# Paged attention of the samples: all scores in the first 16 steps, one softmax for eight samples, values in eight late steps from two buffers

## The chip, the cores and the metric

The kernel runs on one core of a Trainium2 chip. A core has a matrix engine (TensorE, PE in the rows, with its weight loads as PEld), a vector engine (DVE), a scalar engine (ACT), GpSimd (POOL) and a sync engine (SP), which here issues nearly all DMAs. Each engine takes its instructions in the order of its own program, and the engines meet only at semaphores. The metric is the device time of one execution in microseconds; lower is better.

## What is computed

One inference step of a hybrid decoder layer, for a prompt of 1024 tokens and for eight samples of four tokens each. The change touches one part of it, the forgetting attention ("fox", four heads of 64). The prompt attends to itself, causally. Each sample attends to 2048 past tokens, which lie in 16 pages of 128 tokens scattered over a pool, and to its own four new tokens:

```python
fox_past = (cache_k[l][page_table].reshape(dec_b, past, FOX_HEADS, HEAD_DIM),
            cache_v[l][page_table].reshape(dec_b, past, FOX_HEADS, HEAD_DIM),
            cache_logf[l][page_table].reshape(dec_b, past, FOX_HEADS))

def fox_attend(q, cq, qpos, k_all, v_all, c_allT):
    s = jnp.einsum('bqhd,bkhd->bhqk', q, k_all) * (HEAD_DIM ** -0.5)
    s = s + jnp.swapaxes(cq, 1, 2)[..., None] - c_allT[:, :, None, :]
    mask = jnp.arange(k_all.shape[1])[None, :] <= qpos[:, None]
    p = jax.nn.softmax(jnp.where(mask, s, -jnp.inf), axis=-1)
    return jnp.einsum('bhqk,bkhd->bqhd', p, v_all)
```

Here `cq` and `c_allT` are running sums of the log forget values. A page of keys or of values is 128 x 256 numbers of 32 bits, 128 KB; there are 128 pages of keys and 128 of values.

## The kernel before

The layer is a sequence of blocks: projections, gated linear attention with convolution and pooling, `fox` (line 1018), the output projection, the mixture of experts. At the end of a block all engines meet, so a later end of `fox` moves all that follows.

`fox` begins with a prologue: PE spreads the prompt's running sums over the partitions with eight matmuls (line 1322, copied out by ACT, line 1149), then makes the sums over pages (lines 1326 to 1336) from which DVE builds the samples' bias (line 1212). Then comes a loop of 32 steps (`LAST` is 38 with its run-out). A step n does two things at once:

- one tile of the prompt: 128 queries of one head against all keys up to them. Tile i (0 to 7, four heads each) has i+1 blocks of 128 keys. PE: scores (line 1381), two steps later transposes of the probabilities (line 1412) and the product with the values (line 1433). DVE: forget terms (line 1277), mask (1281), maximum (1283, 1287), and at last the division (1303, 1308). ACT: the exponential (1182) and copies out of PSUM (1175, 1165).
- a quad of the samples: four pages of keys of one sample. PE turns them (line 1394), ACT and DVE copy them out (1159, 1291), one step later PE multiplies them with the queries (1423), ACT copies the scores out (1178), another step later PE turns these (1370) and DVE adds the bias into the sample's score tile `S` (1257).

Four quads make a sample. `sample_at(n, phase)` puts the rest of a sample into the five steps after its last quad: column maxima (1263), their maximum over the partitions through a PE transpose and a matmul (1354, 1243, 1245, 1359), subtraction (1249) and exponential (1187), column sums (1297, 1443), the product with the sixteen pages of values (1445, 1449), the copy to `orow` (1313), the gathering of the four column groups (1348), and the division into `mixT` (1231, 1235). With this comes a rule for PSUM bank 7, which all these share: the turn of the scores (1370) waits until the sample's small steps have been read.

The order of the DMAs is written out by hand in SP's program. `load_k(b)` reads each page's number into a register (line 1106), waits at the head of a quad until the quad four before it has been turned (`k_tr`), and issues the page (line 1109) into one of four places of `kpg`. `load_v(b)` uses the same registers again, waits until the values of the sample before have been used (`s_pv`), and issues sixteen pages (line 1116) into the only value buffer, `vpg`. The order is keys 0, keys 1, values 0, keys 2, values 1, and so on:

```python
pages.append(e.value_load(m.pages[0:1, k:k + 1], min_val=0, max_val=POOLPG - 1))
if g == 0 and b:
    e.wait_ge(k_tr, NQ * b + j - 3)
e.dma_start(kpg[:, j, g, :].unsqueeze(1),
            m.cache_k[0, ds(pages[k], 1)].rearrange("a t h d -> t a (h d)")).then_inc(k_in[j], 16)
```

Of the kernel before, what the change touches and what calls it, by code (L numbers as in the profile page):

```python
# [21 lines left out]
P = 128  # L22
# [995 lines left out]
def fox(nc, m):  # L1018
# [10 lines left out]
    NQ = NPG // QG  # L1029
    F4 = slice(FROW, FROW + H)  # L1030
    with ctx:
# [5 lines left out]
        vpg = sb("vpg", [P, NPG, W])  # L1037
        kT = sb("kT", [P, 2, 2, QG * PAGE])
# [3 lines left out]
        cdiag = sb("cdiag", [NS, NS, H])  # L1042
        cq = sb("cq", [P, DEC_B, DEC_L, H])
        bias = sb("bias", [P, DEC_B, NPG, DEC_L, H])
        snew = sb("snew", [NS, DEC_B, DEC_L, H])
# [3 lines left out]
        S = sb("S_fox", [P, 2, NPG + 1, CG])  # L1049
        cmax, csum = sb("cmax", [P, R]), sb("csum", [P, R])  # L1050
        rmax, maxdiag = sb("rmax", [R, 1]), sb("maxdiag", [R, R])
        sinv, orow = sb("sinv", [P, R]), sb("orow", [P, W])
        nmax, rsum, rinv, pmax = sb("nmax", [P, 4]), sb("rsum", [P, 4]), sb("rinv", [P, 4]), sb("pmax", [P, 4])
        ot = sb("ot", [P, 2, P])
# [3 lines left out]
        b_q, b_s = ps[:, 7, 0:PAGE], ps[:, 7, PAGE:2 * PAGE]  # L1058
        b_max, b_bc = ps[0:R, 7, 256:384], ps[:, 7, 384:400]
        b_pv, b_sum, b_ot = ps[:, 7, 0:W], ps[:, 7, 400:400 + R], ps[:, 7, 416:416 + 2 * R]  # L1060
# [6 lines left out]
        k_in, v_in = [sem(f"k_in{i}") for i in range(4)], sem("v_in")  # L1067
        k_tr, k_o0, k_o1 = sem("k_tr"), sem("k_o0"), sem("k_o1")
        s_q, s_qo, s_qt, s_ev, s_max, s_row, s_shift, s_exp, s_col, s_pv, s_div, s_small, s_out = (
            sem("samp_" + n) for n in ("q", "qo", "qt", "ev", "max", "row", "shift", "exp", "col", "pv", "div", "small", "out"))  # L1070
# [3 lines left out]
        assert N == DEC_B * NQ  # L1074
        LAST = N + 6
# [13 lines left out]
        def sample_at(n, phase):  # L1089


            b, rest = divmod(n - NQ - 1 - phase, NQ)
            return b if rest == 0 and 0 <= b < DEC_B else None

        with nc.Block() as block:

            @block.sync
            def _(e):

                pages = []  # L1100

                def load_k(b):
                    for j in range(NQ):
                        for g in range(QG):
                            k = b * NPG + QG * j + g
                            pages.append(e.value_load(m.pages[0:1, k:k + 1], min_val=0, max_val=POOLPG - 1))
                            if g == 0 and b:
                                e.wait_ge(k_tr, NQ * b + j - 3)
                            e.dma_start(kpg[:, j, g, :].unsqueeze(1),
                                        m.cache_k[0, ds(pages[k], 1)].rearrange("a t h d -> t a (h d)")).then_inc(k_in[j], 16)  # L1110
# [12 lines left out]
                load_v(DEC_B - 1)  # L1123

            @block.gpsimd
            def _(e):
                e.indirect_dma_start(out=lfp[:], out_offset=None,
                                     in_=m.cache_logf[0].rearrange("n t h -> n (t h)"),
                                     in_offset=bass.IndirectOffsetOnAxis(ap=m.pages_col[:, 0:1], axis=0)).then_inc(lf_in, 16)
                e.memset(S[:], 0.0)  # L1130
                e.memset(qbd[:], 0.0)
                e.drain()
                e.memset(S[:, :, :, 0:R], NEG)
                e.drain()
                for g in range(QG):
                    e.tensor_copy(quarters[CG * g:CG * g + CG, :], m.ident[CG * g:CG * g + CG, CG * g:CG * g + R])
                    e.drain()
# [5 lines left out]
                e.drain().then_inc(qbd_ready, 1)  # L1143

            @block.scalar
            def _(e):
                for n in range(2 * H):
                    e.wait_ge(ck_mm, n + 1)
                    e.copy(ck[:, n // 2, n % 2 * 512:n % 2 * 512 + 512], ps[:, n % 4, :]).then_inc(ck_out, 1)

                for n in range(2):
                    e.activation(m.mixT[:, 4 + n, :], m.Z[:, ZCB + n, :], ACT.Silu, bias=m.ln_b[:, n:n + 1])
                for n in range(LAST):
                    if n < N:

                        e.wait_ge(k_tr, n + 1)
                        if n >= 2:
                            e.wait_ge(s_q, n - 1)
                        e.copy(kT[:, n % 2, 0, :], ps[:, 5, :]).then_inc(k_o0, 1)  # L1159
# [16 lines left out]
                    if 1 <= n <= N:  # L1176
                        e.wait_ge(s_q, n)
                        e.copy(srow[:, (n - 1) % 2, :], b_q).then_inc(s_qo, 1)
# [5 lines left out]
                    b = sample_at(n, 2)  # L1184
                    if b is not None:
                        e.wait_ge(s_shift, b + 1)
                        e.activation(S[:, b % 2, :, 0:R], S[:, b % 2, :, 0:R], ACT.Exp).then_inc(s_exp, 1)

            @block.vector
            def _(e):  # L1190
# [14 lines left out]
                e.tensor_tensor(cdiag[:], m.ident[0:NS, 0:NS].unsqueeze(2).broadcast_to([NS, NS, H]),  # L1205
# [4 lines left out]
                e.drain()  # L1210
                for h in range(H):
                    e.tensor_tensor(bias[:, :, :, :, h], cq[:, :, :, h].unsqueeze(2).broadcast_to([P, DEC_B, NPG, DEC_L]),
                                    ps[:, 6, h * P:(h + 1) * P].rearrange("p (b g) -> p b g", g=NPG).unsqueeze(3).broadcast_to([P, DEC_B, NPG, DEC_L]),
                                    ALU.subtract)
                rows = snew[:].rearrange("p b l h -> p (b l) h")
                e.tensor_tensor(rows, ps[0:NS, 5, P:2 * P].rearrange("p (t h) -> p t h", h=H),
                                cq[0:NS].rearrange("p b l h -> p (b l) h"), ALU.add)
                e.drain()
                e.tensor_tensor(rows, rows, cnew[:].unsqueeze(1).broadcast_to([NS, NS, H]), ALU.subtract)
                e.drain()  # L1220
                e.tensor_tensor(rows, rows, nneg[:].unsqueeze(2).broadcast_to([NS, NS, H]), ALU.add)
                e.drain().then_inc(page_sums, 1)
                e.wait_ge(qbd_ready, 1)
                e.wait_ge(ck_out, 2 * H)
                def sample_steps(n):

                    b = sample_at(n, 4)
                    if b is not None:

                        e.wait_ge(s_small, 3 * b + 3)  # L1230
                        e.reciprocal(sinv[:], b_sum)
                        e.drain()
                        for h in range(H):
                            o, c = HD * (h % 2), h // 2
                            mm = e.tensor_tensor(m.mixT[o:o + HD, 2 + c, SEQ + DEC_L * b:SEQ + DEC_L * b + DEC_L],
                                                 b_ot[o:o + HD, R * c:R * c + R].rearrange("p (q h) -> p h q", h=H)[:, h, :],
                                                 sinv[o:o + HD, :].rearrange("p (q h) -> p h q", h=H)[:, h, :], ALU.mult)
                        mm.then_inc(s_out, 1)
                    b = sample_at(n, 1)
                    if b is not None:  # L1240

                        e.wait_ge(s_small, 3 * b + 1)
                        e.tensor_reduce(rmax[:], b_max, AX.X, ALU.max)
                        e.drain()
                        e.tensor_scalar(maxdiag[:], m.ident[0:R, 0:R], rmax[:], None, ALU.mult).then_inc(s_row, 1)
                    b = sample_at(n, 2)
                    if b is not None:
                        e.wait_ge(s_small, 3 * b + 2)
                        e.tensor_tensor(S[:, b % 2, :, 0:R], S[:, b % 2, :, 0:R], b_bc.unsqueeze(1).broadcast_to([P, NPG + 1, R]),
                                        ALU.subtract).then_inc(s_shift, 1)  # L1250
                    if 2 <= n < N + 2:

                        b, j = (n - 2) // NQ, (n - 2) % NQ
                        e.wait_ge(s_qt, n - 1)
                        if j == 0 and b >= 2:
                            e.wait_ge(s_pv, b - 1)
                        e.tensor_tensor(S[:, b % 2, QG * j:QG * j + QG, 0:R], b_s.rearrange("p (g r) -> p g r", r=CG)[:, :, 0:R],
                                        bias[:, b, QG * j:QG * j + QG].rearrange("p g l h -> p g (l h)"), ALU.add).then_inc(s_ev, 1)
                    b = sample_at(n, 0)
# [968 lines left out]
```

## Time and profile before

| | us |
|---|---|
| median of 3 runs (1424.22 to 1431.37) | 1425.82 |
| the profiled execution | 1428.05 |
| its span, first to last instruction | 1426.3 |
| `fox`, first instruction to last write of `mixT` | 470.4 to 771.0 |
| of it the loop, from the first score matmul | 494.8 to 771.0 |

The profile shows one execution. Busy time is given by engine; PE's is modelled and is no measure of how much work it does. The granted clock is that of PE, 1.0 for 2.4 GHz and 0.5 for 1.2 GHz; over the whole span its mean is 0.865. A suffix q (SPq, DVEq) means the engine's sequencer: waiting or issuing.

### The profile page before, as it was taken

What the parts mean: (1) busy time and instruction counts of PE and PEld (TensorE: products, weight loads), DVE (VectorE), ACT (ScalarE), POOL (GpSimd) and SP (SyncE); (2) the same over time, 40 slices, a digit from 0 to 9 for tenths busy, and PEclk for the clock granted to TensorE, in tenths of its full rate; (3) what the DMA queues carried; (4) which work ended last, traced back from release to release, by engine and by line L of the source; (5) the groups of instructions that cost most, each with busy time, mean ns of one, the idle gap of its engine ahead of it and who ended that gap; (6) DMA issues with size and microseconds to landing.
All of it is one profiled execution on the core that took longest, in us unless ns stands there. A gap on an engine that the chain in (4) does not pass through costs nothing. (4 is left out here: it accounts for less than half of the span.)

```text
span 1426.3 us, 20136 instructions
## 1 busy us (share of the span) xinstructions
PE 1164.4 (82%) x6633; PEld 954.6 (67%) x6633; DVE 870.0 (61%) x1294; ACT 576.7 (40%) x858; POOL 207.8 (15%) x217
## 2 busy tenths in 40 slices
PE   0799998697366688888984999787999889899992
PEld 0679998594243365566662999755877678688881
DVE  0740699385877454455442423466989779799990
ACT  2221221224412232223332201215878668688880
POOL 3121222002500100000000000001124122233211
PEclk9999999798595577788775998878999899999996
DMA  5301111001100255444225402376996899777425
GB/s 148 93 30 44 46 45 45 23 26 27 32 1 18 70 151 158 127 128 120 86 60 176 138 1 89 148 304 240 391 386 206 320 339 365 267 236 244 123 31 151
DMA packets 92074, 200.84 MB, mean 141 GB/s; under 512 B 17675, under 2 KB 75376, under 8 KB 85756
## 3 DMA queue, kind: packets, MB, share of 16 engines
q1 hardware_dynamic: 81228, 164.51, 32.6%
q0 software_dynamic: 8064, 29.04, 8.1%
q10 hardware_dynamic: 2704, 6.29, 1.3%
q8 instruction: 44, 0.72, 0.2%
q14 instruction: 34, 0.28, 0.1%
HBM read 175.69 MB, written 28.74 MB: 143 GB/s over the span
## 5 line engine op out<-in xcount | busy, mean ns | idle before, releaser
L2012 DVE TENSOR_TENSOR w_lo<-raw_gu,w_hi 128x1024 fp32r<-128x1024 f32 x176 | 205.7, 1220 | 57.0 <-ACT w_hi L1845 54.4
L1845 ACT CAST w_hi<-raw_gu 128x1024 fp32r (+1 forms) x176 | 179.6, 1053 | 47.0 <-PE ps L2079 38.8
L2079 PE MATMUL ps<-w_hi,hg_hi 128*128 128x512 f32 x352 | 143.3, 407 | 11.2 <-DVE w_lo L2012 8.7
L2079 PE MATMUL ps<-w_lo,hg_hi 128*128 128x512 f32 x352 | 140.4, 399 | 0.0
L2079 PE MATMUL ps<-w_hi,hg_lo 128*128 128x512 f32 x352 | 140.2, 398 | 0.0
L199 PE MATMUL ps<-hT_hi,wz_hi 128*128 128x352 f32 x384 | 127.7, 332 | 0.0
L199 PE MATMUL ps<-hT_lo,wz_hi 128*128 128x352 f32 x384 | 124.5, 324 | 0.0
L199 PE MATMUL ps<-hT_hi,wz_lo 128*128 128x352 f32 x384 | 124.3, 324 | 0.0
L2012 DVE TENSOR_TENSOR w_lo<-raw_d,w_hi 128x1024 fp32r<-128x1024 f32 x88 | 104.9, 1223 | 5.2 <-ACT w_hi L1845 2.7
L1845 ACT CAST w_hi<-raw_d 128x1024 fp32r (+1 forms) x88 | 90.9, 1053 | 20.2 <-PE ps L2079 20.2
L199 PE MATMUL ps<-wo_hi,mix_hi 128*128 128x256 f32 (+1 forms) x288 | 83.7, 291 | 14.4 <-DVE mix_lo L1550 14.4
L460 DVE SCALAR_TENSOR_TENSOR Z<-Z,tapT 128x1023 f32<-128x1023 f32 (+29 forms) x60 | 89.9, 1540 | 2.3
L380 ACT COPY Z<-ps 128x352 f32<-128x352 f32 x48 | 21.7, 452 | 169.5 <-PE ps L199 169.5
L2079 PEld LDWEIGHTS ps<-w_hi,hg_hi 128*128 128x128 f32 x352 | 68.4, 194 | 26.6 <-DVE w_lo L2012 10.1
L199 PE MATMUL ps<-wo_lo,mix_hi 128*128 128x256 f32 (+1 forms) x288 | 83.4, 290 | 0.0
L199 PE MATMUL ps<-wo_hi,mix_lo 128*128 128x256 f32 (+1 forms) x288 | 82.9, 288 | 0.0
L2079 PEld LDWEIGHTS ps<-w_hi,hg_lo 128*128 128x128 f32 x352 | 68.0, 193 | 14.6
L2079 PEld LDWEIGHTS ps<-w_lo,hg_hi 128*128 128x128 f32 x352 | 68.6, 195 | 13.6
L1159 ACT COPY kT<-ps 128x512 f32<-128x512 f32 x32 | 18.7, 586 | 145.3 <-PE ps L1394 145.3
L199 PEld LDWEIGHTS ps<-hT_hi,wz_hi 128*128 128x128 f32 x384 | 72.7, 189 | 1.4 <-issue 0.2
L199 PEld LDWEIGHTS ps<-hT_lo,wz_hi 128*128 128x128 f32 x384 | 72.5, 189 | 1.4 <-issue 0.2
L2079 PE MATMUL ps<-w_hi,he_hi 128*128 128x512 f32 x176 | 69.5, 395 | 4.4 <-DVE he_lo L2031 3.2
(425 smaller groups left out, 2440.6 us busy)
## 6 DMA issues: line engine op xcount, KB each, us to landing
raw_gu<-in_exp_w_gate SPq DMA_DIRECT2D x16, 2048.0 KB, 9.2
raw_gu<-in_exp_w_up SPq DMA_DIRECT2D x16, 2048.0 KB, 9.5
raw_d<-in_exp_w_down SPq DMA_DIRECT2D x16, 2048.0 KB, 14.4
kpg<-in_cache_k SPq DMA_DIRECT2D x128, 128.0 KB, 2.1
vpg<-in_cache_v SPq DMA_DIRECT2D x128, 128.0 KB, 2.4
wz<-in_w_in SPq DMA_DIRECT2D x16, 512.0 KB, 4.1
wo<-in_w_out SPq DMA_DIRECT2D x4, 1024.0 KB, 8.4
x<-in_x_prompt SPq DMA_DIRECT2D x8, 512.0 KB, 10.6
```

Source lines behind the costliest of these rows:

```text
L199: i = e.matmul(out, a, b, start=(k == n == 0), stop=(k == len(pairs) - 1 and n == 2))
L380: e.copy(m.Z[:, z, cols(n % NCH)], ps_z[:, n % 4, 0:CH]).then_inc(z_out, 1)
L460: e.scalar_tensor_tensor(out=y[:, c, lag:SEQ], in0=u[:, c, 0:SEQ - lag], scalar=tapT[:, c, k:k + 1], in1=y[:, c, lag:SEQ], op0=ALU.mult, o ...
L1159: e.copy(kT[:, n % 2, 0, :], ps[:, 5, :]).then_inc(k_o0, 1)
L1845: e.copy(to, raw).then_inc(hi_done, 1)
L2012: e.tensor_tensor(w_lo[:, slot_, :], raw, w_hi[:, slot_, :].bitcast(F32), ALU.subtract).then_inc(lo_done, 1)
L2079: i = e.matmul(out, a, b[:, w, cols], start=(first and n == 0), stop=(last and n == 2))
```

## The change

The loop keeps its 32 prompt steps, and its run-out becomes three steps. The samples' work is spread in another way:

- Steps 0 to 15 (`HALF` = 16) do two quads each: quads 2n and 2n+1 are turned, multiplied, turned back and added. `S` now has room for all eight samples, and the bias is written into it in the prologue, so that the scores are added in place.
- Then one softmax for the eight samples together: maxima at step 16, their maximum over the partitions at 17, the subtraction at 18, the exponential at 19, the sums at 20 and 21. DVE and ACT do each in two instructions, of four samples each.
- The values of the samples follow at steps 20, 21, 23, 24, 26, 27, 29 and 30. There are two value buffers: `vpg`, and the four places of `kpg`, free once the last quad has been turned. ACT makes the copy to `orow`; the division of all samples is made once, at step 32.
- SP's order: keys of quads 0 to 7, values 0, keys of quads 8 to 31, values 1 to 7. Each page, of keys or values, reads its own number. Values 1 wait for the last turned quad, values b (from 2 on) for the product b-2 in the same buffer.
- In the prologue the eight spreading matmuls come as four, the first page sums, and four more; `page_sums` reaches 3 one DVE instruction after the bias, and the first key transpose waits for it, the first score doesn't. GpSimd clears the larger `S` after it has written the queries.
- Small tiles (`cmax`, `csum`, `maxdiag`, `sinv`, `orow`, `cdiag`, `snew`) move into space of tiles that are no longer read.

```diff
+        HALF = NK // 2
-        LAST = N + 6
+        LAST = N + 3
+        MAX_AT, BEST_AT, SHIFT_AT, EXP_AT, SUM_AT = HALF, HALF + 1, HALF + 2, HALF + 3, HALF + 4
+        PV_AT = [HALF + 4 + 3 * (b // 2) + b % 2 for b in range(DEC_B)]
+        OT_AT = [max(n + 1, SUM_AT + 2) for n in PV_AT]
 ...
+                def page(k):
+                    return e.value_load(m.pages[0:1, k:k + 1], min_val=0, max_val=POOLPG - 1)
+                def load_k(q):
+                    for g in range(QG):
+                        at = page(QG * q + g)
+                        if g == 0 and q >= 4:
+                            e.wait_ge(k_tr, q - 3)
+                        e.dma_start(kpg[:, q % 4, g, :].unsqueeze(1),
+                                    m.cache_k[0, ds(at, 1)].rearrange("a t h d -> t a (h d)")).then_inc(k_in[q % 4], 16)
                 def load_v(b):
-                    if b:
-                        e.wait_ge(s_pv, b)
                     for g in range(NPG):
-                        e.dma_start(vpg[:, g, :].unsqueeze(1),
-                                    m.cache_v[0, ds(pages[b * NPG + g], 1)].rearrange("a t h d -> t a (h d)")).then_inc(v_in, 16)
+                        at = page(NPG * b + g)
+                        if g == 0 and b == 1:
+                            e.wait_ge(k_tr, NK)
+                        if g == 0 and b >= 2:
+                            e.wait_ge(s_pv, b - 1)
+                        e.dma_start(vbuf[b % 2][:, g, :].unsqueeze(1),
+                                    m.cache_v[0, ds(at, 1)].rearrange("a t h d -> t a (h d)")).then_inc(v_in[b % 2], 16)
-                load_k(0)
+                for q in range(8):
+                    load_k(q)
+                load_v(0)
+                for q in range(8, NK):
+                    load_k(q)
                 for b in range(1, DEC_B):
-                    load_k(b)
-                    load_v(b - 1)
-                load_v(DEC_B - 1)
+                    load_v(b)
 ...
+                def values(b):
+                    e.wait_ge(s_exp, b // HB + 1)
+                    e.wait_ge(v_in[b % 2], 16 * NPG * (b // 2 + 1))
 ...
+                        if n == HALF:
+                            e.wait_ge(s_ev, NK)
 ...
+                    if n < HALF:
+                        turn_keys(a)
+                        if n:
+                            scores(a - 1)
+                    if n == BEST_AT:
+                        e.wait_ge(s_red, 1)
+                        e.transpose(b_max, cmax.rearrange("p b r -> p (b r)"), m.ident[:]).then_inc(s_small, 1)
 ...
+                    if n < HALF:
+                        if n:
+                            turn_rows(a - 1)
+                        turn_keys(a + 1)
+                        scores(a)
+                    for b in ot_of(n):
+                        gather_groups(b)
 ...
+                    if n < HALF:
+                        turn_rows(a)
+                    if n == HALF - 1:
+                        scores(NK - 1)
+                        turn_rows(NK - 1)
+                    for b in pv_of(n):
+                        values(b)
```

## Rows read from the trace of the kernel before

**Rows 1.** Windows view: prologue, steps 0 to 15, later steps, run-out; columns as headed.

```profile
core 0: us, PE busy (x) PEld busy (x) DVE busy (x) ACT busy (x) POOL busy (x), PEclk, DMA share, GB/s
470.00:494.80 24.80, 17.73 (x32) 7.75 (x32) 7.84 (x22) 6.82 (x10) 4.89 (x12) 0.50 0.32 96
494.80:593.00 98.20, 84.68 (x605) 58.87 (x605) 49.25 (x150) 29.72 (x86) 0.00 (x0) 0.70 0.50 148
593.00:744.00 151.00, 128.22 (x925) 91.34 (x925) 74.09 (x191) 44.59 (x106) 0.00 (x0) 0.81 0.34 101
755.60:770.90 15.30, 11.16 (x61) 7.17 (x60) 3.20 (x13) 1.38 (x4) 0.00 (x0) 0.50 0.32 97
```

**Rows 2.** Waits of the loop, 494 to 771: total us, times, longest.

```profile
PE ps L1370 <- DVE mixT L1235: 18.4, 7, 4.0
...
PE ps L1370 <- DVE maxdiag L1245: 5.8, 7, 1.2
...
PE ps L1394 <- DMA kpg<-in_cache_k: 3.2, 1, 3.2
```

**Rows 3.** Waits of SP's own queue, 470 to 772, same columns.

```profile
SPq L1116 <- PE ps L1449: 65.5, 6, 32.0
SPq L1109 <- PE ps L1394: 17.6, 6, 8.2
```

**Rows 4.** Timeline of SP: start, us from first to last issue, count.

```profile
471.41 17.34 SPq L1109 DMA_DIRECT2D kpg<-in_cache_k  x16
...
523.68 16.83 SPq L1109 DMA_DIRECT2D kpg<-in_cache_k  x16
...
636.33 7.74 SPq L1116 DMA_DIRECT2D vpg<-in_cache_v  x16
```

**Rows 5.** Lines 1106, 1109 and 1116: ns least/median/most, first and last start.

```profile
L1106 SPq TENSOR_LOAD <-pages x128: 262/268/483, 470.4 to 702.3; - x128
...
L1109 SPq DMA_DIRECT2D kpg<-in_cache_k x128: 337/338/965, 471.4 to 703.1; - x128
...
DMA to landing us min/median/max: 1.9/2.1/3.3
...
L1116 SPq DMA_DIRECT2D vpg<-in_cache_v x128: 332/381/1118, 514.6 to 760.0; - x128
```

**Rows 6.** Timeline of the prologue and the first step: start, us, what, idle before.

```profile
470.42 13.99 PE L1322 MATMUL ps<-CF,ident 4*128 4x512 f32 x16 [11.81 <-PEq L667]
...
485.36 0.16 DVE L1200 COPY page_carry<-ps 128x4 f32<-128x4 f32 x1 [9.10 <-PE ps L1328]
...
494.81 0.79 PE L1381 MATMUL ps<-Z 64*128 64x128 f32 x2 [5.18 <-DVEq L1222]
...
495.54 1.97 PE L1394 MATMUL ps<-ident,kpg 128*128 128x128 f32 x8
...
497.68 14.63 SPq L1109 DMA_DIRECT2D kpg<-in_cache_k  x14
```

**Rows 7.** Timeline of late steps, PE at 2.4 GHz.

```profile
669.95 1.93 PE L1449 MATMUL ps<-vpg,S_fox 128*32 128x256 f32 x32
...
702.44 1.98 PE L1381 MATMUL ps<-Z 64*128 64x512 f32 x4
...
707.52 1.77 PE L1433 MATMUL ps<-V,Z 128*128 128x64 f32 x14
```

**Rows 8.** Timeline of the run-out, PE at 1.2 GHz.

```profile
756.34 3.68 PE L1433 MATMUL ps<-V,Z 128*128 128x64 f32 x16 [0.73 <-ACT Z L1175]
...
764.73 3.64 PE L1449 MATMUL ps<-vpg,S_fox 128*32 128x256 f32 x32
...
770.32 0.68 DVE L1235 TENSOR_TENSOR mixT<-ps,sinv 64x4 f32<-64x4 f32 x4
```

**Rows 9.** Groups of DVE's instructions in the loop: busy us, mean ns, idle before.

```profile
L1263 DVE TENSOR_REDUCE cmax<-S_fox 128x16 f32<-128x272 f32 x8 | 5.0, 625 | 0.6
...
L1249 DVE TENSOR_TENSOR S_fox<-S_fox,ps 128x272 f32<-128x272 f32 x8 | 3.5, 438 | 11.0 <-PE ps L1359 11.0
```

More of the change, by code:

```diff
@@ L1143, in _ @@
                 e.drain().then_inc(qbd_ready, 1)
+                e.memset(S[:], 0.0)
+                e.drain()
+                e.memset(S[:, :, NPG, 0:R], NEG)
+                e.drain().then_inc(qbd_ready, 1)
+                for g in range(QG):
+                    e.tensor_copy(quarters[CG * g:CG * g + CG, :], m.ident[CG * g:CG * g + CG, CG * g:CG * g + R])
+                    e.drain()
+                e.drain().then_inc(qbd_ready, 1)
             @block.scalar
@@ L1183, in _ @@
                                      accum_out=rsum[:, n % 4:n % 4 + 1]).then_inc(p_exp, 1)
[L1184 to L1187, printed above, removed]
+                    if n == HALF - 1:
+                        rows_out(NK - 1)
+                    if n == EXP_AT:
+                        for k, part in enumerate(halves):
+                            e.wait_ge(s_shift, k + 1)
+                            e.activation(S[:, part, :, 0:R], S[:, part, :, 0:R], ACT.Exp).then_inc(s_exp, 1)
+                    for b in pv_of(n):
+                        e.wait_ge(s_pv, b + 1)
+                        e.copy(orow[:, b % 2, :], b_pv[b % 2]).then_inc(s_div, 1)
             @block.vector
@@ L1265, in _, with by_half @@
+                def by_half(op):
+                    for part in halves:
+                        i = op(S[:, part, :, 0:R], part)
+                    return i
                 for n in range(LAST):
-                    if sample_at(n, 4) is None:
-                        sample_steps(n)
+                    a = 2 * n
                     if n < N:
@@ new lines, in _ @@
+                    if n == SUM_AT:
+                        e.wait_ge(s_exp, 2)
+                        by_half(lambda s, part: e.tensor_reduce(csum[:, part, :], s.rearrange("p b g r -> p b r g"), AX.X, ALU.add)).then_inc(s_red, 1)
+                    if n == SUM_AT + 1:
+                        e.wait_ge(s_small, 3)
+                        e.reciprocal(sinv, b_sum).then_inc(s_red, 1)
+                    if n == OT_AT[-1] + 1:
+                        e.wait_ge(s_small, 4)
+                        for h in range(H):
+                            o, c = HD * (h % 2), h // 2
+                            e.tensor_tensor(m.mixT[o:o + HD, 2 + c, SEQ:TOK], b_ot[o:o + HD, c].rearrange("p b (l h) -> p h (b l)", h=H)[:, h, :],
+                                            sinv[o:o + HD, :].rearrange("p (q h) -> p h q", h=H)[:, h, :], ALU.mult)
@@ L1315, in _, with broadcast_sums @@
             @block.tensor
             def _(e):
[L1318 to L1323 removed]
+                def broadcast_sums(part):
+                    for h in range(H):
+                        if part:
+                            e.wait_ge(ck_out, h + 1)
+                        e.matmul(ps[:, h, :], m.ident[F4, FROW + h:FROW + h + 1].broadcast_to([H, P]),
+                                 m.CF[F4, part * 512:part * 512 + 512], start=True, stop=True).then_inc(ck_mm, 1)
@@ L1333, in _ @@
                     e.transpose(ps[:, 6, h * P:(h + 1) * P], cpg[:, h, :], m.ident[:])
[L1334 removed]
+                e.matmul(ps[:, 5, 0:P], m.ones[0:NS, :], cdiag.rearrange("p t h -> p (t h)"), start=True, stop=True)
                 for c in range(2):
@@ new lines, in turn_keys @@
+                def turn_keys(q):
+                    e.wait_ge(k_in[q % 4], 16 * QG * (q // 4 + 1))
+                    if q == 0:
+                        e.wait_ge(page_sums, 3)
+                    else:
+                        e.wait_ge(k_o0, q)
+                        e.wait_ge(k_o1, q)
+                    for c in range(2):
+                        for g in range(QG):
+                            mm = e.transpose(ps[:, 5 + c, g * PAGE:(g + 1) * PAGE], kpg[:, q % 4, g, c * P:c * P + P], m.ident[:])
+                    mm.then_inc(k_tr, 1)
@@ new lines, in scores, with turn_rows @@
+                def scores(q):
+                    e.wait_ge(k_o0, q + 1)
+                    e.wait_ge(k_o1, q + 1)
+                    for c in range(2):
+                        for g in range(QG):
+                            mm = e.matmul(b_q[CG * g:CG * g + CG, :], qbd[:, c, q // NQ, :], kT[:, q % 2, c, g * PAGE:(g + 1) * PAGE],
+                                          start=(c == 0), stop=(c == 1))
+                    mm.then_inc(s_q, 1)
+                def turn_rows(q):
+                    e.wait_ge(s_qo, q + 1)
+                    if q:
+                        e.wait_ge(s_ev, q)
+                    e.transpose(b_s, srow[:, q % 2, :], m.ident[:]).then_inc(s_qt, 1)
@@ new lines, in values @@
+                def values(b):
+                    e.wait_ge(s_exp, b // HB + 1)
+                    e.wait_ge(v_in[b % 2], 16 * NPG * (b // 2 + 1))
+                    out = b_pv[b % 2]
+                    if b >= 2:
+                        e.wait_ge(s_div, b - 1)
+                    else:
+                        e.wait_ge(k_o0, NK)
+                        e.wait_ge(k_o1, NK)
+                    e.matmul(out[0:CG, :], S[0:NS, b, NPG, :], m.V[0:NS, NT - 1, W:2 * W],
+                             start=True, stop=False, skip_group_check=True)
+                    for g in range(NPG):
+                        o = CG * (g % QG)
+                        mm = e.matmul(out[o:o + CG, :], S[:, b, g, :], vbuf[b % 2][:, g, :],
+                                      start=(0 < g < QG), stop=(g >= NPG - QG), skip_group_check=True)
+                    mm.then_inc(s_pv, 1)
@@ L1372, in _, with gather_groups @@
+                def gather_groups(b):
+                    e.wait_ge(s_div, b + 1)
+                    if b == 0:
+                        e.wait_ge(s_red, 4)
+                        e.wait_ge(qbd_ready, 3)
+                    for c in range(2):
+                        mm = e.matmul(b_ot[:, c, b, :], orow[:, b % 2, c * P:c * P + P], quarters[:], start=True, stop=True)
+                    if b == DEC_B - 1:
+                        mm.then_inc(s_small, 1)
                 for n in range(LAST):
+                    a = 2 * n
```

271 lines of the change are left out of this document (95 added, 176 removed).

## The prediction

> **What bounds the kernel now.** I read the stretches first [rows 1]: the loop takes 276 us, in which PE looks busy for 85%, but at a mean granted clock of 0.70 in steps 0 to 15 and 0.81 in the later steps, and DVE for half of it. So PE's own order of work sets the pace, with gaps. The waits say which [rows 2]: 18.4 us for the samples' last division and 5.8 us for their maximum, both in front of the turn of the scores; for keys PE waits once, 3.2 us, and for values the view lists no wait. Then SP's queue [rows 3]: it stands 65.5 us waiting for a value buffer and 17.6 us for a key place. So today SP has 83 us to spare in about 290, and PE is the bound. The reader should keep that spare time in mind, since the change spends it.
>
> **What a page costs SP.** Sixteen pages of keys take 16.83 us from the first to the last issue, 0.34 of it the last issue: 16.49/15 = 1.10 us a page. The first sixteen take 17.34, 1.13 a page. I use 1.11. Sixteen pages of values take 7.74 us, 7.36/15 = 0.49 a page [rows 4]. The issue itself is nearly the same for both, 0.34 and 0.38 us; what a key page has besides is the reading of its number, 0.27 us for the register load and the rest for the register operations behind it, all in SP's own order [rows 5]. The landing takes 2.1 us but overlaps the next pages, so it does not set the rate.
>
> The Trainium skill ("DMA: Bandwidth & Descriptors", section "Latency and other measured facts") gives a register load a floor of about 0.6 us. The row has 0.27 us, so the measurement decides; by the page's figure each page would be dearer by 0.33 us, and the last 96 pages by an estimated 32 us.
>
> **What the change does to SP.** The value pages now read their numbers too: 128 x (1.11 - 0.49) = 79 us more on SP, against 83 us that were spare. But the spare time was made of waits that the new order also has, so the two do not cancel. I follow SP's program.
>
> *The prologue* gains. The eight spreading matmuls take 13.99 us, and DVE waits 9.10 us for the page sums behind them [rows 6]. With four ahead, the sums come 7 us earlier, and DVE's carry work (1.5 us, during which PE stood) lies beside the other four. The release of the first key transpose comes one addition earlier, and the first score no longer stands in front of it: 0.7 and 0.8 us. Together 3.0 us: SP, which after its first 16 pages waits for the first turned quad and goes on at 497.7, goes on at 494.7. If the cover on DVE fails, the 1.5 us are lost. GpSimd's larger clearing ends some 6 us before DVE asks for it (1.0 us for a quarter of the size now, so 4 us), and costs nothing.
>
> *The first half* is then set by SP: 112 pages of keys and 16 of values in a row. The last key page is issued at 494.7 + 127 x 1.11 = 635.7 and lands at 637.8. PE is faster: two quads and a small prompt step come to 5 to 6.5 us at 2.4 GHz and 8 to 11 at 1.2 GHz (key transposes 1.97 us there [rows 6], about half at full clock), against 8.9 us of SP for eight pages, and the four key places take up the slower steps. So PE, the bound today, waits for keys. Today's sixteen steps end at 593.0 [rows 1]; this is the first loss, some 50 us.
>
> *From the last keys to the first late score* lie one transpose group, two score groups, a prompt product and two turns with their copies: 4.7 us at full clock, 7.8 at half, more if PE lags. I take 7: step 16 begins at 645.
>
> *Steps 16 to 20* lead to the first value product. Without the samples' part a late step is scores, transposes and product: at seven tiles 1.98 + 1.0 + 1.77 us with gaps between [rows 7], so for five tiles about 4 at full clock, 7 at half. I take 5.2, near the lower end, as the second half's mean clock was 0.81 [rows 1]: 4 x 5.2 = 20.8. On top come what the others must see done: the maxima, eight times 0.625 less some fixed cost, 4.5 us on DVE with PE's transpose of step 17 and all behind it waiting; the subtraction, eight times 0.438 less the same, 2.6 us ahead of the next step's scores on DVE [rows 9]; the first exponential 1.1; the product of step 20 with its seventeen matmul pairs 2.5. Sum 31.5, bounds 24 (all at 2.4 GHz) and 41 (all at 1.2 GHz). So the first value product is done at 677, not before 668. The sums at steps 20 and 21 hold PE for another 4 us, but SP no longer waits for that.
>
> *The values* are the second loss. Values 1 go out at once after the last keys and are there by 661. Values 2 need the buffer that product 0 frees at 677. From there SP issues six samples, 96 pages, without another wait: each product is 15 us or more ahead of the load that needs its buffer, because a load takes 16 x 1.11 = 17.8 us and steps with a product take about 12. The last page is issued at 677 + 0.2 + 95 x 1.11 = 782.7 and lands at 784.8. Before, a sample's values took 8 us of SP.
>
> *The run-out.* PE stands at the end of step 30 until then. Behind it in PE's order are product 7, step 31 with scores, transposes and product of eight tiles, transposes and product of steps 32 and 33, and the last turn and copy. A product of eight tiles costs 3.68 us and a sample's values 3.64 at 1.2 GHz [rows 8], the latter 1.93 at 2.4 GHz [rows 7]. So 17 us at full clock and 32 at half. After a wait of several us the clock was 0.5 for the whole run-out of before [rows 1], so I take 27: the end at 812.
>
> **Sum.** Before, the last write of `mixT` ends at 771.0 [rows 8]. 812 - 771 = +41 us. Against the profiled execution, 1428.05 us with a span of 1426.3, that is 1469; against the median of the runs, 2.2 us below it, 1467. What I save in waits, 18.4 + 5.8 us and most of the old run-out, is real, but PE would now wait for SP in those places. DVE and ACT do the same softmax work in fewer, larger pieces; hidden, but for the pieces counted above.
>
> **Rivals.**
>
> *SP stays hidden, and the kernel gets faster.* If the number's reading ran beside the issue of the page before, a page would cost SP some 0.5 us, as value pages do now. Then PE sets the end: 16 double steps at about 7.3 us from 494.7 make 612; of today's 178 us from 593.0 on, some 20 us of waits, 32 us of key work and 5 us of run-out go and 5 us of softmax pieces come: 126. The end is at 738, 33 us earlier: 1393. It decides from a page price below about 0.9 us. Against it: both groups of sixteen key pages [rows 4], at the start and in the middle of the loop, show 1.10 to 1.13 us. Chance 0.04.
>
> The Trainium skill ("DMA: Bandwidth & Descriptors", section "Issuing engines are not separate DMA queues") says that the time to start a DMA is usually small beside the DMA itself. By that rule this rival would hold. Here 1.10 us of SP stand against 2.1 us to landing, and the landings overlap while SP's steps do not, so the trace speaks against it.
>
> *No difference.* SP's chain as I have it, but values 2 not held by product 0: the last landing at 660 + 107 + 2 = 769, run-out 17: 786, +15 us, 1441. To come within 0.5%, page prices must fall too, to about 1.0. Chance 0.03.
>
> *PE falls behind SP as well.* If the waits for pages keep PE at 1.2 GHz all through, a first-half step of 10 to 11 us is dearer than SP's 8.9, steps 16 to 20 take 41 and the run-out 32: 637.8 + 13 + 41 + 108 + 32 = 832, +61 us, 1487. For it speaks that the clock was 0.70 in a half with less waiting than there will be; against it, that PE working without gaps at 1.2 GHz came back to 2.4 within some 20 us today. Chance 0.12.
>
> **How the numbers follow.** The forecast has 0.81. Its own bounds: all small (4.7, 24 and 17 us) gives 637.8 + 4.7 + 24 + 108 + 17 = 791, +20, 1446; all large, without a lag, 1482. The range reaches a little into the third rival, 1447 to 1485. A measurement of this kernel can tell about 0.5% from no change. Faster 0.04, same 0.03, slower 0.93.
>
> **What would show it.** In the new profile SP's pages of values should lie 1.1 us apart; PE's key transposes should wait for DMAs in the first half, and the value products for DMAs in the second; step 16's first score should start near 645; SP's longest wait should be for product 0, ending near 677; the last value page should land near 785. The prediction is wrong if value pages come at 0.5 us, if steps 0 to 15 end before 620, or if PE never waits for a page.

## The result and the profile after

The changed kernel takes 1469.85 us in the median (1462.52 to 1476.03), the kernel before 1425.82 (1419.02 to 1431.37) on the same chips: a ratio of 1.0308, 95% interval 1.0273 to 1.0343. It is slower by 44.0 us; forecast was +41 and 1467.

The profiled execution of after is the shortest of its five, 1462.52 us with a span of 1460.5. The last write of `mixT`, the end of the changed block, lies at 813.4 us against 771.0 before: +42.4. The block itself began 2.0 us earlier in this execution (468.4 us, [rows 5] has 470.4), so it became some 44 us longer, which is what the medians say. Everything behind it, which no edit touches, took 647.2 us in this execution and 655.3 in before's; over the profiles of this study that rest was either 647 to 648 or 653 to 656 us, whatever the edit. So I read the change from the end of the block and from the medians, not from the two spans.

The stretches first (windows view of after: prologue, steps 0 to 15, later steps to the last value page, run-out; the columns are those of [rows 1]):

```profile
core 0: us, PE busy (x) PEld busy (x) DVE busy (x) ACT busy (x) POOL busy (x), PEclk, DMA share, GB/s
468.40:492.00 23.60, 19.65 (x39) 9.10 (x40) 9.44 (x22) 6.82 (x10) 7.45 (x12) 0.50 0.33 100
492.00:641.90 149.90, 104.47 (x929) 71.77 (x928) 56.17 (x156) 44.42 (x117) 0.00 (x0) 0.78 0.40 115
641.90:785.00 143.10, 109.84 (x592) 67.40 (x592) 55.10 (x111) 34.38 (x73) 0.00 (x0) 0.70 0.33 98
785.00:813.40 28.40, 22.52 (x130) 16.66 (x128) 6.09 (x19) 6.68 (x13) 0.00 (x0) 0.65 0.06 19
```

Steps 0 to 15 took 98.2 us and now take 149.9; they do more work (929 matmuls for 605), but PE is busy for only 70% of them. Then SP's queue (timeline of SP in after: start, us from first to last issue, what, count):

```profile
528.67 106.94 SPq L1115 DMA_DIRECT2D kpg<-in_cache_k  x96
638.68 16.82 SPq L1125 DMA_DIRECT2D kpg<-in_cache_v  x16
680.58 17.15 SPq L1125 DMA_DIRECT2D vpg<-in_cache_v  x16
698.50 17.18 SPq L1125 DMA_DIRECT2D kpg<-in_cache_v  x16
...
770.27 17.38 SPq L1125 DMA_DIRECT2D kpg<-in_cache_v  x16
```

Sixteen value pages now take 17.15 us, as the keys do, where they took 7.74 in [rows 4]; most pages of either follow the one before by 1.10 us, about one in sixteen by 1.4 (no view shows why), so that the mean is 1.12. From 680.58 on, the six groups follow each other every 17.94 us without a wait. What SP and PE still wait for (waits view of after, SP's own queue from 470 to 815 us, then PE from 494 to 814; us in total, times, longest):

```profile
SPq L1125 <- PE ps L1410: 24.3, 1, 24.3
SPq L1115 <- PE ps L1379: 5.6, 1, 5.6
SPq L1125 <- PE ps L1379: 2.3, 1, 2.3
```

```profile
PE ps L1379 <- DMA kpg<-in_cache_k: 42.1, 17, 19.3
...
PE ps L1406 <- issue: 25.8, 5, 8.8
```

SP's 83 us of waits [rows 3] have become 32, and PE's one wait of 3.2 us for keys [rows 2] has become 42.1. Line 1406 is the first matmul of a value product. The view puts its five waits down to "issue", but each of them ends 0.1 us after the last page of its sample has landed, the last of them at 789.53 (landing 789.43): they are waits for pages. The bound has moved from PE to SP's sequencer.

### The profile page after: what moved, and what is told of

Same layout as the page of the kernel before. It is cut to its first block and busy times, and to the rows that moved or that the text cites. A ratio compares the mean times of both kernels' runs of the same rounds, so it can differ in the third digit from the quotient of the medians.

```text
span 1460.5 us, 20461 instructions
## 1 busy us (share of the span) xinstructions
PE 1165.3 (80%) x6598; PEld 943.5 (65%) x6598; DVE 859.1 (59%) x1211; ACT 583.0 (40%) x860; POOL 213.7 (15%) x217
## 5 line engine op out<-in xcount | busy, mean ns | idle before, releaser
L1284 DVE SCALAR_TENSOR_TENSOR Z<-ps,lft,Z 128x512 f32<-128x512 f32 (+3 forms) x48 | 28.2, 615 | 90.2 <-PE ps L1436 90.0
L1379 PE MATMUL ps<-ident,kpg 128*128 128x128 f32 x256 | 43.0, 322 | 47.1 <-DMA kpg<-in_cache_k 42.1
L1546 POOL DMA_DIRECT2D normed_rows<-h x9 | 4.9, 540 | 484.5 <-DVE h L1627 484.5
```

Of the source, the lines that this page charges most:

```text
L1284: mm = e.scalar_tensor_tensor(out=s[:, 512 * g:512 * g + w], in0=ps[:, g, 0:w], scalar=m.lft[:, i, H + h:H + h + 1], in1=ck[:, h, 512 * g: ...
L1379: mm = e.transpose(ps[:, 5 + c, g * PAGE:(g + 1) * PAGE], kpg[:, q % 4, g, c * P:c * P + P], m.ident[:])
L1546: e.dma_start(m.h2d[t * P:t * P + rows_of(t), :], h2[0:rows_of(t), t % 2, :]).then_inc(h2_sent[t % 2], 16)
```

## The experiments

The theory: a page costs SP 1.10 us when its number is read, SP alone sets the times of the last key and of the last value page, and the new order in itself is a gain. The main rival: PE, often at 1.2 GHz, sets the pace, and cheaper pages would bring little. A second one: values 2, held back until product 0 is done, are the whole loss.

In the table "keys" is the landing of the last key page, "product 0" the end of the first value product, "values" the landing of the last value page, "end" the last write of `mixT`, all in us of the profiled execution; the block starts at 468.0 to 471.0 us in all of them, so a difference between two rows can be off by up to 3 us. Ratios are to the kernel before.

| kernel | keys | product 0 | values | end | median | ratio, 95% |
|---|---|---|---|---|---|---|
| after | 637.4 | 680.4 | 789.4 | 813.4 | 1469.85 | 1.0308, 1.0273 to 1.0343 |
| e1: value numbers not read | 629.8 | 675.0 | 732.9 | 759.1 | 1413.46 | 0.9914, 0.9887 to 0.9940 |
| e2: no number read | 581.6 | 632.7 | 691.7 | 721.4 | 1371.50 | 0.9624, 0.9587 to 0.9660 |
| e4: a third value buffer | 636.9 | 680.6 | 771.9 | 791.4 | 1449.29 | 1.0175, 1.0137 to 1.0212 |
| e5: values issued by GpSimd | 620.5 | 668.0 | 784.0 | 803.4 | 1459.54 | 1.0250, 1.0209 to 1.0291 |
| e7: four numbers at once | 609.7 | 652.6 | 738.6 | 762.6 | 1417.03 | 0.9946, 0.9923 to 0.9970 |
| e8: the same, bounds not checked | 580.9 | 631.3 | 693.7 | 715.0 | 1374.48 | 0.9637, 0.9582 to 0.9692 |
| e10: SP and GpSimd share all pages | 594.9 | 643.8 | 727.4 | 747.0 | 1402.55 | 0.9844, 0.9817 to 0.9872 |
| before | | | | 771.0 | 1425.82 | 1 |
| e3: before, value numbers read again | | | | 791.8 | 1455.14 | 1.0218, 1.0176 to 1.0260 |
| e9: before, cheap key numbers | | | | 767.6 | 1423.66 | 0.9984, 0.9958 to 1.0009 |

**e1, value pages without their numbers.** After, with fixed pages for the values; the samples' values so come from other pages than the table names.

```diff
-                        at = page(NPG * b + g)
+                        at = NPG * b + g
...
-                                    m.cache_v[0, ds(at, 1)] ...
+                                    m.cache_v[0, at:at + 1] ...
```

> The new kernel, but SP does not read the numbers of the value pages; it takes pages 0 to 127 in order, so the samples' values are those of other pages. Theory (SP's 1.1 us a page sets the pace): a value page costs SP about 0.5 us. The last key page lands 10 us earlier, near 628, step 16 begins near 632, product 0 is done near 670, and from there PE and no load sets the pace: end of the block near 778 in place of 813, so about 35 us less than the new kernel, 1425 to 1440 us. Rival (PE sets the pace, through its clock and the common softmax, and SP's waits only follow): within 8 us of the new kernel, 1460 to 1475.

Measured 1413.46 us, 56 below after and 12 below the fastest that was expected. A value page costs SP 0.47 us, the last lands 56 us earlier, and the end moves by 54. That the rival (PE sets the pace) falls was expected; the size was not. Timeline of SP in e1, then the windows view from product 0 to the end, first of after, then of e1:

```profile
675.04 7.46 SPq L1125 DMA_DIRECT2D vpg<-in_cache_v  x16
```

```profile
680.40:813.40 133.00, 100.44 (x590) 62.98 (x590) 37.41 (x86) 30.13 (x63) 0.00 (x0) 0.72 0.32 96
675.00:759.10 84.10, 76.98 (x590) 50.54 (x590) 37.42 (x86) 29.80 (x63) 0.00 (x0) 0.97 0.50 151
```

The same 590 matmuls take 133.0 us at a mean granted clock of 0.72 in after and 84.1 us at 0.97 in e1. With fewer waits PE was also granted more clock, and I had priced its own work at the old one.

**e2, no numbers at all.** The same edit for the keys, too, which then also come from other pages.

> As the run before, and the numbers of the key pages are not read either; keys too come from pages 0 to 127 in order. Theory: with 0.5 us a page SP runs ahead everywhere and PE sets the pace in both halves: steps 0 to 15 take some 117 us, step 16 begins near 612, the block ends near 740 (725 to 760), 1380 to 1415 us. Rival (PE sets the pace already): steps 0 to 15 still end near 640, and the time stays within 8 us of the run with fixed value pages.

Measured 1371.50 us, another 42 us, below the expected range again. Windows view of steps 0 to 15 and waits view of e2:

```profile
494.00:595.00 101.00, 90.66 (x933) 63.62 (x932) 55.71 (x157) 44.23 (x117) 0.00 (x0) 0.94 0.58 175
```

```profile
PE ps L1379 <- DMA kpg<-in_cache_k: 2.8, 1, 2.8
```

Against after's second row above: 101 us for 149.9 with the same matmuls, PE busy for 90% of it at a clock of 0.94, and one wait of 2.8 us for keys in place of 42.1. So the order itself, without the price of the numbers, is 54 us faster than before; the numbers cost it 98 us, 56 at the values and 42 at the keys. That e1 and e2 take other pages, and in order, is no rival: e8 takes the pages of the table and comes within 3 us of e2.

**e3, the price alone in the old order.** Before, with the number of each value page read from the table again rather than kept in a register.

```diff
+                        k = b * NPG + g
+                        at = e.value_load(m.pages[0:1, k:k + 1], min_val=0, max_val=POOLPG - 1)
...
-                                    m.cache_v[0, ds(pages[b * NPG + g], 1)] ...
+                                    m.cache_v[0, ds(at, 1)] ...
```

> The kernel before, in its old order, but SP reads the number of each value page again. Theory: the dearer page alone costs little in the old order, since SP had 83 us to spare there for 79 us more: a sample's 32 pages take 35.4 us against 32 to 42 us of PE for four steps, and only the last sample's values, which stand in the open, come 10 us later: 10 to 25 us more than the kernel before, 1436 to 1451 us. Rival (the reading alone explains the loss): about 44 us more, near 1470.

Measured 1455.14 us, 4 us above the range; the block ends 20.8 us later than before's, the median is 29 higher (the profiled execution, 1449.40 us, is the shortest of the four). Timeline of SP and waits of SP and PE in e3:

```profile
549.92 17.46 SPq L1118 DMA_DIRECT2D vpg<-in_cache_v  x16
```

```profile
SPq L1117 <- PE ps L1451: 17.9, 2, 17.2
```

```profile
PE ps L1396 <- DMA kpg<-in_cache_k: 21.2, 3, 13.1
PE ps L1447 <- DMA vpg<-in_cache_v: 8.1, 1, 8.1
```

SP's 65.5 us of waits for value buffers [rows 3] shrink to 17.9, yet PE now waits 21.2 us for keys and 8.1 for values. The spare time was not where the old order could use all of it: a value load of 17 us stands in front of key pages that are wanted sooner. So the price alone is a loss of 2.2% (1.8 to 2.6) in the old order; in the new one, which needs more of SP in a row, the same price at the values is the 56 us of e1.

**e4, a third value buffer.** After, with values 2 going out before product 0: a third buffer in tiles that are free by then, and each load waiting for the product three samples back.

```diff
...
-                        if g == 0 and b >= 2:
-                            e.wait_ge(s_pv, b - 1)
...
+                        if g == 0 and b == 2:
+                            e.wait_ge(s_q, NK)
+                        if g == 0 and b >= 3:
+                            e.wait_ge(s_pv, b - 2)
...
```

> The new kernel with a third value buffer, in space that is free by then (the turned keys and two rows of Z), so that values 2 wait for the last score matmul and not for product 0. Theory: SP goes on at about 657 in place of 680, the last value page lands near 765, and the block ends near 792, some 20 us less: 1443 to 1455 us. Rival (PE sets the pace): no change, 1460 to 1475.

Measured 1449.29 us, in the range, the end at 791.4 for 792 expected. Timeline and wait of SP in e4:

```profile
638.26 16.83 SPq L1135 DMA_DIRECT2D kpg<-in_cache_v  x16
655.86 9.25 SPq L1135 DMA_DIRECT2D Z<-in_cache_v  x8
...
680.78 17.17 SPq L1135 DMA_DIRECT2D vpg<-in_cache_v  x16
```

```profile
SPq L1135 <- PE ps L1420: 6.2, 1, 6.2
```

After's wait of 24.3 us is 6.2 here, and the last value lands 17.5 us sooner, which is one load of sixteen pages. The wait for product 0 is a real part of the loss, some 21 us, but not the whole: with it nearly gone the kernel is still 1.75% slower than before. The second rival falls.

**e5, values from GpSimd.** After, with the loop of `load_v` moved as it stands into GpSimd's program, behind its clearing; SP keeps the keys.

```diff
-                for q in range(8):
+                for q in range(NK):
                     load_k(q)
-                load_v(0)
-                for q in range(8, NK):
-                    load_k(q)
-                for b in range(1, DEC_B):
-                    load_v(b)
...
+                for b in range(DEC_B):
+                    load_v(b)
```

> The new kernel, but GpSimd reads the numbers of the value pages and issues them, with the same waits; SP issues keys alone. Theory (each page costs its issuing queue some 1.1 us): without values 0 between the keys the last key lands near 617 in place of 637, step 16 begins near 622 and product 0 is done near 660; then GpSimd's own price decides, which no row shows: at 1.1 us a page the block ends near 793 (1450 us), at half of it near 750 (1405 us). Rival (the reading or the DMA engines and not the queue): step 16 still begins near 642.

Measured 1459.54 us, 10 us above the range. Timeline of GpSimd in e5 (start, us, what, idle before):

```profile
483.96 0.55 POOL L1149 DMA_DIRECT2D vpg<-in_cache_v  x1 [0.57 <-issue]
485.11 0.54 POOL L1149 DMA_DIRECT2D vpg<-in_cache_v  x1 [0.60 <-issue]
```

The same loop costs GpSimd 1.15 us a page; the record of the issue is some 0.54 of it, against 0.34 on SP. As the keys have SP for themselves, step 16 begins at 627.2 instead of 641.9, so the rival (the reading or the DMA engines and not the queue) falls, and product 0 comes 12.4 us earlier than in after. But the last 96 value pages then take 116.0 us from product 0 to the last landing, against 109.0 on SP. I had expected GpSimd to be no slower than SP, and product 0 at 660. Moving a sequencer's work gains nothing in a stretch where it is the only work.

**e7, four numbers in one register load.** After, with one load for four page numbers; each is still checked against its bounds.

```diff
-                    return e.value_load(m.pages[0:1, k:k + 1], min_val=0, max_val=POOLPG - 1)
+                    return nc.values_load_multi_w_load_instructions(m.pages[0:1, k:k + QG], [mybir.EngineType.SP], min_val=0, max_val=POOLPG - 1)[1]
...
+                    numbers = pages4(QG * q)
                     for g in range(QG):
-                        at = page(QG * q + g)
+                        at = numbers[g]
...
```

> The new kernel, but SP reads four page numbers with one register load; each number is still held against its bounds. Theory: of 1.10 us a page the load takes 0.29 and the check of the bounds about 0.28, so a page comes to about 0.88 us: last key near 608, step 16 near 617, product 0 near 655, last value page near 742, end of the block near 766: 1412 to 1428 us, about the kernel before. Rival (the price lies in the issue with a register address): 1455 to 1475.

Measured 1417.03 us, in the range. Timeline of SP and lines of e7:

```profile
522.48 84.24 SPq L1116 DMA_DIRECT2D kpg<-in_cache_k  x96
...
L1108 SPq TENSOR_LOAD <-pages x64: 294/298/511, 469.9 to 733.5; - x64
```

A load of four numbers takes 0.298 us, one of a single number 0.268 [rows 5]. A key page comes to 83.9/95 = 0.88 us; in after the same 95 steps take 106.6 us, 1.12 a page, so 0.24 go. A load of 0.268 less a quarter of one of 0.298 is 0.19 of that.

**e8, the same without the bounds check.** One argument more, at the end of e7's line:

```diff
-... min_val=0, max_val=POOLPG - 1)[1]
+... min_val=0, max_val=POOLPG - 1, skip_runtime_bounds_check_because="page_table holds a permutation of the pool's pages")[1]
```

> As the run before, but the numbers are not held against their bounds (the table holds a permutation of the pool's pages). Theory: a page comes to about 0.6 us, below the 0.9 us at which PE takes over, so the time is nearly that of the run that reads no number at all: end of the block 722 to 735, 1368 to 1390 us, faster than both kernels. Rival: 1455 to 1475.

Measured 1374.48 us, in the range; 3.6% faster than before, with the whole computation done. Windows view of e8, steps 0 to 15 and later steps, then SP's waits:

```profile
492.00:594.00 102.00, 89.33 (x935) 62.35 (x933) 55.64 (x157) 44.14 (x117) 0.00 (x0) 0.96 0.59 173
594.00:703.00 109.00, 98.09 (x648) 62.91 (x647) 57.03 (x116) 36.00 (x77) 0.00 (x0) 0.84 0.45 130
```

```profile
SPq L1128 <- PE ps L1413: 31.7, 1, 31.7
SPq L1116 <- PE ps L1382: 18.4, 7, 14.3
```

From the third sample on SP does not wait in either kernel. Timeline of SP at that place, first of e7, then of e8:

```profile
652.82 12.55 SPq L1128 DMA_DIRECT2D vpg<-in_cache_v  x16
...
723.94 12.92 SPq L1128 DMA_DIRECT2D kpg<-in_cache_v  x16
```

```profile
631.46 10.21 SPq L1128 DMA_DIRECT2D vpg<-in_cache_v  x16
...
682.05 9.63 SPq L1128 DMA_DIRECT2D kpg<-in_cache_v  x16
```

From the first page of the third sample to that of the eighth, 80 pages, are 71.1 us in e7, 0.89 a page, and 50.6 us in e8, 0.63 a page; so the check of the bounds is 0.26 us a page, about as much as the single register load. SP now waits 18.4 us for key places, PE is busy for 88 and 90%, and the bound is back on PE.

**e9, cheap numbers in the old order.** Before, with e8's read for the keys.

> The kernel before, in its old order, with key numbers read four at once and not held against their bounds. Theory: in the old order PE sets the pace and SP has 83 us to spare, so cheaper pages gain little: 1412 to 1428 us. Rival (cheap pages gain in any order, the new order has no part in it): 1385 us or less.

Measured 1423.66 us, not to be told from before. SP's waits in e9:

```profile
SPq L1118 <- PE ps L1451: 85.8, 7, 32.0
SPq L1111 <- PE ps L1396: 57.2, 13, 16.9
```

What SP saves it waits: 143.0 us in place of 83.1 [rows 3]. So the cheap read alone gains nothing; once the read is cheap, the new order is worth 49 us (e9 to e8).

**e10, two queues.** After, all numbers read and checked singly as there, but SP loads the even quads and samples, GpSimd the odd ones.

```diff
...
+            def loads(e, odd):
+                for q in range(odd, 8, 2):
+                    load_k(e, q)
+                if not odd:
+                    load_v(e, 0)
+                for q in range(8 + odd, NK, 2):
+                    load_k(e, q)
+                for b in range(odd if odd else 2, DEC_B, 2):
+                    load_v(e, b)
...
```

> The new kernel with every number read and checked as in it, but SP issues the even quads and samples and GpSimd the odd ones, with the same waits. Theory: a page costs 1.10 us on SP and 1.15 on GpSimd, but keys come from both at once, one page in 0.56 us together, below the 0.9 us at which PE takes over in steps 0 to 15: step 16 begins near 600, product 0 is done near 635; the even values follow SP's waits for products 0, 2 and 4, the odd ones GpSimd's, 18 us of load against some 20 us of PE for two samples, so the loads are nearly hidden and the block ends near 730 (720 to 745): 1375 to 1400 us. Rival (the reading itself or the DMA engines are shared, so two queues do not help): 1440 us or more.

Measured 1402.55 us, 2.5 us above the range and 67 below after. SP's and GpSimd's waits for value buffers in e10:

```profile
POOL kpg L1122 <- PE ps L1414: 49.8, 3, 30.8
SPq L1122 <- PE ps L1414: 66.8, 3, 53.1
```

Both queues now wait for PE's value products, so neither is the bound for long. What remains against e8 lies in two places. Product 0 is done 12.5 us later; ahead of it PE waits 13.6 us once for keys, those that SP issues behind values 0. From product 0 to the end e10 takes 103.2 us at a granted clock of 0.82, e8 83.7 us at 0.98. PE's waits for value pages are 6.8 us of these 19.5: one load still takes its 18 us from the product that frees the buffer, while I had counted the rate of two queues. The rest went with the lower clock; why the clock was lower is not shown.

The Trainium skill ("DMA: Bandwidth & Descriptors", section "Issuing engines are not separate DMA queues") says that issuing from several engines "will only save the time on the sequencer it takes to initiate the DMA, which is usually small relative to the DMA itself". The first half agrees with e10, since the sequencer's time is just what was saved; the second does not fit this kernel, where that time came to 67 us.

## Why the prediction was right

**SP's price of a page** was the step on which all rested: 1.11 us forecast for both kinds, 1.10 measured, and the value pages went from 0.49 to it. e1 and e2 show that it is the cause: without the numbers 98 us go, and e8, which reads the true ones cheaply, gives back 95. Its parts lie in the line view of the register load, first of after, then of e8 (ns least/median/most, first and last start):

```profile
L1108 SPq TENSOR_LOAD <-pages x256: 262/268/482, 468.4 to 786.6; - x128
L1108 SPq FUSED_REGOPS  x256: 152/152/192, 468.9 to 786.9; - x128
L1108 SPq SEQ_ASSERT  x256: 18/18/37, 469.2 to 787.1; - x128
```

```profile
L1108 SPq TENSOR_LOAD <-pages x64: 295/302/513, 469.0 to 688.7; - x64
```

The two lines that e8 lacks are the check of the bounds. In the trace of after, from the start of one to the start of the next, the load takes 0.30 us, the check 0.27, and the address and the issue 0.53 (0.47 with a fixed address in e1): together the 1.10.

**The prologue.** SP was to go on at 494.7; it does at 493.14 (497.68 in [rows 6]). But 2.0 of these 4.5 us are the block's earlier start; the gain is 2.6 us for 3.0 forecast. GpSimd's clearing of the whole tile costs 3.72 us, for 4 forecast, and nothing waits for it.

**The first half.** Last key landing at 637.4, forecast 637.8. PE's key transposes wait for DMAs 17 times. The timeline of PE in after shows one wait in the steps and where step 16 begins:

```profile
533.96 1.97 PE L1379 MATMUL ps<-ident,kpg 128*128 128x128 f32 x8 [19.25 <-DMA kpg<-in_cache_k]
...
641.93 1.31 PE L1436 MATMUL ps<-Z 64*128 64x512 f32 x4 [0.41 <-DVE S_fox L1266]
...
650.31 0.48 PE L1445 MATMUL ps<-ident,cpg 128*128 128x128 f32 x1 [3.32 <-DVE cpg L1318]
...
676.73 3.64 PE L1410 MATMUL ps<-vpg,S_fox 128*32 128x256 f32 x32
```

**The link to step 16** was too long: forecast 7 us for 645, measured 4.5 for 641.9, the value for full clock.

**Steps 16 to 20** were too short: forecast 31.5 us within 24 to 41, measured 38.5 (680.4 less 641.9). The mechanisms are in the rows: PE waits 3.32 us for the maxima, whose two reductions take 4.0 us for 4.5 forecast, and the two subtractions 2.6 for 2.6. What failed was the clock: I took 5.2 us a step, near full speed, by the 0.81 of the old second half [rows 1]. Windows view from step 16 to the end of product 0, first of after, then of e2:

```profile
641.90:680.40 38.50, 31.92 (x130) 21.08 (x130) 23.78 (x43) 10.94 (x23) 0.00 (x0) 0.61 0.16 48
594.30:632.70 38.40, 31.84 (x130) 20.98 (x130) 23.84 (x43) 10.94 (x23) 0.00 (x0) 0.61 0.13 40
```

The stretch was granted 0.61, and product 0 itself takes 3.64 us, the time of [rows 8] at 1.2 GHz, not the 1.93 of [rows 7]. In e2, where no page is dear, it takes the same time at the same clock, so this miss has nothing to do with the pages. The two misses cancel in part: product 0 at 680.4 for 677.

**The values.** Six loads without a wait, as forecast; first issue 680.58 for 677.2, last landing 789.4 for 784.8. The extra us is the step to each next sample: 17.94 us for sixteen pages instead of 17.76.

**The run-out** took 24.0 us for 27 forecast, within 17 and 32: the clock was 0.65 rather than the 0.50 of before's [rows 1]. The block's end is at 813.4 for 812, and counted from the block's start some 3 us later than forecast. So two sizes were off by 7 and 3 us, both with the clock; they cancelled in part, with the link's 2.5 us besides, and the early start hid 2.0 us of what remained. That the sum came out nearer than its terms is luck; that SP's pages are some 250 us of the block's 345 (144 for the keys from 493.1 to 637.4, 109 for the values from product 0 on) is not.

**The rivals.** "SP stays hidden" was right about its own condition: with cheap pages the kernel is faster (e2, e8). The runs put the turning point between 0.88 us a page (e7, 0.5% faster than before) and 1.12 (after), which the forecast of about 0.9 fits. Its price was off, 1393 forecast and 1371.50 in e2, and all of it in the first half: the 16 double steps were sized at 7.3 us each, 117 in all, and took 101 at a granted clock of 0.94; from there to the end 126 us were forecast and some 127 measured. "No difference" was half there: e4 takes away most of the wait for product 0, and 20.6 us go, but not the rest. "PE falls behind SP" did not occur: the first half's clock was 0.78, above before's 0.70, and the keys, not PE, ended it. The argument against it, that the clock came back within some 20 us, was weaker than it sounds: in before's own trace it stayed at 0.50 from 526.9 to 554.2 us, with PE busy for 85%.

Left open: why the stretch from product 0 to the end was granted 0.72 in after and 0.97 in e1. The runs show that, with the new order, fewer and shorter waits of PE went with a higher clock, in e1, e2 and e8 alike; nothing was run that changes the waits and leaves the work in place, or the other way round.

## What to carry to other kernels

Count what a sequencer does for each transfer, not only the issue: here 0.34 of 1.10 us was the DMA instruction, and nearly all the rest was reading and checking the address that it uses and handing it over. Before spending a queue's idle time, ask whether that time lies where the new work has to lie, and try the price alone in the old order (e3) and the order alone without the price (e2): together they tell a bad order from a good one that is paid for too dearly. When a new order makes the issuing engine the bound, first make its step cheaper (e8: 95 us from 1469.85), since a second queue (e10) or another buffer (e4) gives back less.

## What the runs showed of the hardware that I had not expected

- A register load of four numbers takes 0.298 us, of one 0.268: the number of values hardly counts.
- The check of an address's bounds costs about as much on SP as loading it, 0.26 us a page, and is worth 43 us of this kernel (e7 to e8).
- The record of the issue of a 128 KB page is 0.54 us on GpSimd and 0.34 on SP; the whole step is 1.15 us on GpSimd and 1.10 on SP (e5, after).
- With the new order, the kernels in which PE waits less also had more clock: in steps 0 to 15 it was 0.78 in after, 0.94 in e2 and 0.96 in e8, with PE busy for 70, 90 and 88%. Busy time alone does not tell it: before had 0.70 with PE busy for 86%.
- From step 16 to product 0, where the common softmax makes PE wait for DVE, the clock was 0.61 in after and in e2 alike, however dear a page was, and 0.53 in e1.
